# The feed-forward down weights of a hybrid decoder layer: eleven transfers of 1 MB instead of twenty-two of 512 KB

### What is the reference?

```python
    h = rms_norm(x, lp["g_ffn_pre"])
    gt, up = jnp.split(h @ lp["w_gate_up"], 2, axis=-1)
    f = (jax.nn.silu(gt) * up) @ lp["w_down"]
    x = x + rms_norm(f, lp["g_ffn_post"])
```

### What was edited?

The down weights go in pairs of 128-row slices. `PAIRED` lists the first slots of neighbouring pairs; each pair of loads takes the pair of slots whose later use is the earliest, waits for both loads that held them, and is one DMA of 1 MB that counts on the semaphore of the first slot. `place_loads` now returns the semaphore with its count, and a list of earlier loads.

```diff
+PAIRED = [0, 2, 4, 6, SLOTS, SLOTS + 2, SLOTS + 4, MIX_AT - 4, MIX_AT - 2, MIX_AT, MIX_AT + 2, AFTER_AT, AFTER_AT + 2]
...
     for i in range(N_LOADS):
+        if i >= B_DOWN:
+
+            if (i - B_DOWN) % 2:
+                continue
+            at = min(PAIRED, key=lambda n: (max(last[n], last[n + 1]), n))
+            before = [last[at], last[at + 1]]
+            uses[landed_by(at)] += 1
+            for j in range(2):
+                places.append((at + j, (landed_by(at), uses[landed_by(at)]), before))
+                last[at + j] = i + j
+            continue
...
-        places.append((at, uses[landed_by(at)], last[at]))
+        places.append((at, (landed_by(at), uses[landed_by(at)]), [last[at]]))
...
+    def slot_pair(b):
+
+        at = PLACES[b][0]
+        if at < SLOTS:
+            return w_slot[:, at:at + 2]
+        if at < SLOTS + MORE_SLOTS:
+            return w_more[:, at - SLOTS:at - SLOTS + 2]
+        if at >= AFTER_AT:
+            return (w_after if at > AFTER_AT else v_late)[:, :]
+        if at >= MIX_AT:
+            return w_mix[:, at - MIX_AT:at - MIX_AT + 2]
+        return (w_late if at < MIX_AT - INV_SLOTS else w_inv)[:, :]
...
             for i, (name, kind, k, c0, *width) in enumerate(LOADS):
-                at, uses, before = PLACES[i]
-                if before >= 0:
-
-                    sp.wait_ge(tile_done, before + 1)
-                    if before in SAMPLE_STEPS:
-                        sp.wait_ge(smp_step, SAMPLE_STEPS[before])
+                at, (lands, uses), before = PLACES[i]
+                if i >= B_DOWN and (i - B_DOWN) % 2:
+                    continue
+                if max(before) >= 0:
+
+                    sp.wait_ge(tile_done, max(before) + 1)
+                    steps = [SAMPLE_STEPS[n] for n in before if n in SAMPLE_STEPS]
+                    if steps:
+                        sp.wait_ge(smp_step, max(steps))
...
+                elif i >= B_DOWN:
+                    dst, src = slot_pair(i), A[name][0][P * k:P * k + 2 * P, :].rearrange("(s p) c -> p s c", s=2)
                 else:
...
-                sp.dma_start(dst, src).then_inc(w_landed[landed_by(at)], 16)
+                sp.dma_start(dst, src).then_inc(w_landed[lands], 16)
...
             def landed(b):
-                at, uses, _ = PLACES[b]
-                pe.wait_ge(w_landed[landed_by(at)], 16 * uses)
+                _, (lands, uses), _ = PLACES[b]
+                pe.wait_ge(w_landed[lands], 16 * uses)
```

More of the change, by code:

```diff
@@ L575, in _ @@
                     sp.dma_start(dst[:, first], src[:, first]).then_inc(first_landed[i], 16)
-                    rest.append((dst[:, last], src[:, last], at))
+                    rest.append((dst[:, last], src[:, last], lands))
                     if i == 2:
@@ L580, in _ @@
                             if n <= len(rest):
-                                dst, src, at = rest[n - 1]
-                                sp.dma_start(dst, src).then_inc(w_landed[landed_by(at)], 16)
+                                dst, src, lands = rest[n - 1]
+                                sp.dma_start(dst, src).then_inc(w_landed[lands], 16)
                     continue
-                sp.dma_start(dst, src).then_inc(w_landed[landed_by(at)], 16)
+                sp.dma_start(dst, src).then_inc(w_landed[lands], 16)
             sp.wait_ge(out_ready, 2)
@@ L1748, in sample_rows @@
                 for k in range(first, min(taken, last or taken)):
-                    at, uses, _ = PLACES[b + k]
-                    dve.wait_ge(w_landed[landed_by(at)], 16 * uses)
+                    _, (lands, uses), _ = PLACES[b + k]
+                    dve.wait_ge(w_landed[lands], 16 * uses)
                     if k == 0 and n >= 2:
```

### What does the profiler show before the change?

The page is one execution under the profiler, slowest core; times in us unless marked ns, Lnnn a source line. Parts: engine busy times, 40 slices in busy tenths (PEclk is TensorE's granted clock), DMA queues, the critical chain, the costliest instruction groups (busy, mean ns, idle before and its releaser), DMA issues.

```text
span 385.5 us, 7681 instructions; the slowest of 8 cores (381.6 to 385.5 us)
## 1 busy us (share of the span) xinstructions
PE 361.9 (94%) x3189; PEld 220.3 (57%) x3189; DVE 270.3 (70%) x605; ACT 107.8 (28%) x209; POOL 21.9 (6%) x32
## 2 busy tenths in 40 slices
PE   4899999999999999899999999999989899999865
PEld 3788988888444366557788785344554333343212
DVE  1439776676999988569932422798638997989972
ACT  2345443646218023412012301113332301011002
POOL 1020000000200045100000001000000000000000
PEclk9999999999999999999999999999999999999999
DMA  7998694122699660699999725999999999999961
GB/s 179 276 266 215 171 298 149 57 58 62 229 270 301 231 192 18 102 302 260 283 310 317 257 72 178 279 277 320 336 335 324 309 325 326 333 321 327 343 228 41
DMA packets 47267, 91.33 MB, mean 237 GB/s; under 512 B 3040, under 2 KB 27760, under 8 KB 46720
## 3 DMA queue, kind: packets, MB, share of 16 engines
q1 hardware_dynamic: 45600, 82.20, 70.1%
q0 software_dynamic: 1344, 8.06, 6.9%
q10 hardware_dynamic: 288, 0.58, 0.5%
HBM read 89.78 MB, written 1.05 MB: 236 GB/s over the span
## 4 chain that ended last, share of the span: by engine, by line
PE 70%; DVE 13%; DMA 8%; issue 4%; ACT 2%; SPq 1%; another core or an unknown queue 1%; DVEq 0%
PE ps L697 12%; PE ps L672 10%; PE ps L913 7%; PE ps L682 7%; DMA v_late<-in_w_down 5%; PE ps L713 5%; PE ps L917 4%; DVE smp_sum L1761 4%; PE ps L742 4%; DVE conv_y L1611 3%; DMA w_slot<-in_w_in 3%; PE ps L763 2%; PE ps L997 2%; PE ps L1028 2%; PE ps L930 1%
## 5 line engine op out<-in xcount | busy, mean ns | idle before, releaser
L672 PE MATMUL ps<-x_fm,w_slot 128*128 128x257 f32 x192 | 44.2, 382 | 0.0
L672 PEld LDWEIGHTS ps<-x_fm,w_slot 128*128 128x128 f32 x192 | 35.7, 189 | 6.2 <-issue 0.7
L742 PE MATMUL ps<-x_fm,w_slot 128*128 128x257 f32 x96 | 23.4, 404 | 7.1 <-DVE x_fm L1424 5.7
L742 PEld LDWEIGHTS ps<-x_fm,w_slot 128*128 128x128 f32 x96 | 19.3, 204 | 10.5 <-DVE x_fm L1424 5.7
L917 PE MATMUL ps<-w_slot,mem_fm 128*128 128x512 f32 (+1 forms) x64 | 24.8, 510 | 0.0
L913 PE MATMUL ps<-mem_fm,w_more 128*128 128x256 f32 x96 | 24.6, 394 | 0.0
L1611 DVE SCALAR_TENSOR_TENSOR conv_y<-glu_t,prm,conv_y 128x64 f32<-128x64 f32 x120 | 24.1, 276 | 0.0
L697 PE MATMUL ps<-w_slot,t_own 128*64 128x512 f32 (+1 forms) x88 | 20.3, 575 | 0.4 <-ACT t_own L1337 0.3
L913 PEld LDWEIGHTS ps<-mem_fm,w_more 128*128 128x128 f32 x96 | 17.1, 189 | 2.7
L1317 ACT ACTIVATE u_tok<-ps 64x512 f32<-64x512 f32 x8 | 4.7, 592 | 48.8 <-PE ps L1028 48.8
L1761 DVE SCALAR_TENSOR_TENSOR smp_sum<-w_more,t_smp,smp_sum 128x512 f32<-128x512 f32 x26 | 17.5, 746 | 0.0
(11 more groups left out here) (388 smaller groups left out, 700.2 us busy)
## 6 DMA issues: line engine op xcount, KB each, us to landing
w_slot<-in_w_in SPq DMA_DIRECT2D x27, 512.0 KB, 7.9
w_more<-in_w_gate_up SPq DMA_DIRECT2D x11, 512.0 KB, 14.1
w_early<-in_w_in SPq DMA_DIRECT2D x8, 512.0 KB, 8.3
w_slot<-in_w_gate_up SPq DMA_DIRECT2D x8, 512.0 KB, 16.7
w_slot<-in_w_down SPq DMA_DIRECT2D x7, 512.0 KB, 19.4
w_slot<-in_w_v SPq DMA_DIRECT2D x8, 384.0 KB, 5.0
w_more<-in_w_k SPq DMA_DIRECT2D x6, 512.0 KB, 12.6
w_more<-in_w_out SPq DMA_DIRECT2D x6, 512.0 KB, 14.7
```

The lines of the kernel that those rows point to most:

```text
L672: ins = mm(ps[:, bank + a, 0:HALF], w[:, k, :], x_fm[:, k, HALF * a:HALF * a + HALF], start=(k == 0), stop=(k == KT - 1))
L742: ins = mm(ps[:, bank + a, 0:HALF], w[:, k, :], x_fm[:, k, HALF * a:HALF * a + HALF], start=(k == 0), stop=(k == KT - 1))
```

### How fast was the old version?

| what | value |
|---|---|
| median of 3 runs | 392.09 us (388.79 to 392.73) |
| the profiled execution | 387.26 us, its span 385.5 us (core 3, the slowest) |
| spans of the cores | 381.6 to 385.5 us |
| PE busy | 361.9 us (94%) |
| DVE busy | 270.3 us (70%) |
| ACT busy | 107.8 us (28%) |
| moved by DMA | 91.33 MB, mean 237 GB/s |
| last issue of down weights | 357.13 us, landed after 19.16 us |
| issue of the output's store | 382.72 us |

### Did it help?

Change in run time: +0.38%.

| what | before | after |
|---|---|---|
| median of 22 runs | 390.83 us | 392.36 us |
| ratio to before | | 1.0038, 95% interval 1.0023 to 1.0054 |
| the profiled execution | 387.26 us (span 385.5 us, core 3) | 391.59 us (span 389.8 us, core 2) |
| DMA packets | 47267, 91.33 MB | 47091, 91.33 MB |

The changed kernel is slower by 1.5 us, 0.38%; the interval goes from +0.9 to +2.1 us. Medians here are of all runs, while ratios and their intervals leave out the runs in which one die showed a lower clock and ran longer. The two profiled executions differ by 4.3 us, far more than that, so their totals can't be subtracted. The last stage has to be read by itself.

What follows compares the result with a forecast made beforehand. The prediction took the DMA stream to bound the changed stretch and summed 392.09 + 1.08 - 0.5 = 392.7 us. Given the scatter of earlier runs it forecast slightly less, 392.3 us, range 388.8 to 395.6 us.

Steps and rivals of the forecast that it cites:

- The bound: Down product, 340 to 370 us: the core is bound by its DMA stream, busy all the time at 309 to 342 GB/s.
- The backlog: Last down-weight loads: slots free at 349.61 us, 7.5 us ahead of the old issue, so the stream ends where it ended.
- Granularity, +1.08 us: After the last landing TensorE has two slices to do instead of one, 1.08 us each: +1.08 us on the end.
- A tighter stream, -0.5 us: Down-weight transfers: fewer completions might tighten the stream by some 0.5 us, an estimate that no row prices.
- The rival of a slower stream: Down weights run at 309 instead of 340 GB/s, 37.3 instead of 33.9 us: about 396.6 us; slower by over 1%, chance 0.13.
- VectorE off the path: End of kernel: VectorE's last sum begins at 372.52 us, takes 1.41 us, and TensorE reads it only at 379.95 us.
- a stream quicker by a tenth: Down weights: faster by over 1% would need a stream a tenth quicker than any stretch shows; chance 0.09.

### Why was the prediction right, and which term of it missed?

The prediction was 392.3 us and most likely no change beyond 1%; measured were 392.36 us and +0.38%. The main cause of the slowdown is one more slice of TensorE's work behind the last landing: in the profiles it makes 0.83 us, of 1.5 us by the times.

- **The bound.** It said that the DMA stream bounds the last stage. That held: DMA share 0.99 to 1.01 from 340 to 370 us before and after, and TensorE waits for landings in both.
- **The backlog.** It said that waiting for the later of two freed slots would not delay the stream. That held: the last pair's slots were free at 351.58 us and it was issued at 358.00 us. The packets of the down weights took 39.57 us before and 39.68 us after, from the first to the last, and the last 11.5 MB of the stream 37.62 and 37.63 us (means of eight cores).
- **Granularity, +1.08 us.** Right in kind, a quarter too large. The time from the end of the last packet to the store's issue rose from 6.85 to 7.68 us, +0.83 us, on the mean of eight cores. The four matmuls of one slice alone show 1.08 us in the trace but the eight of two slices in a row 1.94 us, so a second slice adds 0.86 us. The term should have come from such a longer row. With the old transfers and only TensorE waiting for two slices at a time, that time was 7.67 us on the cores with a full clock. With the changed kernel's last pair sent as two transfers it was 6.89 us. This shows the cause of these 0.83 us from both sides.
- **A tighter stream, -0.5 us.** It took off half a microsecond for fewer completions. This is the step that failed. No row priced it, and the stream shows nothing of it (the last 11.5 MB took 37.62 and 37.63 us). The eleven completions that went away are 176 of 47267 packets. By the Trainium skill's page "DMA: Bandwidth & Descriptors", section "Bandwidth", transfers should be batched to 1 MiB or more for at least 75% of peak. Its table there is for transfers issued from GpSimd. The loads here are issued from SyncE into a backlog, and they show no gain from 512 KB to 1 MB: 330 GB/s before and 331 GB/s after on average from 340 to 370 us. That the neighbours in the backlog cover what each transfer costs by itself would explain it, but no run here tests that reason.
- **The rival of a slower stream.** It did not come: the last 11.5 MB were no slower in pairs. Its base was wrong too: it reckoned 33.9 us for them at the rate of a good stretch, and they took 37.62 us already before. For a gain of over 1% the prediction named a stream quicker by a tenth; by its own sum the stream would have to be 4.5 us shorter, an eighth of 37.62 us.
- **VectorE off the path.** Held: TensorE read VectorE's sum without a wait, at 384.30 us, only after its own last slices.
- **What is left.** 0.83 us is a little under the lower end of the timed interval (+0.9 to +2.1 us). With ten pairs and only the last sent as two transfers the kernel still timed at ratios to before of 1.0018 (0.9990 to 1.0045) and 1.0029 (0.9963 to 1.0095), and the changed one, run again beside it, at 1.0031 and 1.0025. None of these tells whether 0.7 us more comes from the pairs or from nothing. The difference of the first two profiles, 1.3 us ahead of the first down packet, is no sign of it: counted from the gate/up loads near 300 us to the last packet of weights, the same kernel profiled again came out 2.15 us shorter (73.15 against 75.30 us). On one chip that distance was 73.0 us on the mean of two profiles with single transfers and 72.9 us with pairs, but single profiles there differ by up to 0.85 us. This rest stays open.

The sum came to 392.7 us and was set lower by eye for the scatter of the runs. Taken as a difference, its +0.58 us was too small by 0.9 us: 0.5 us for the gain that did not come, and the open rest, with the granularity term 0.25 us too large on the other side. Counted from its own before, 392.3 us is only 0.2 us slower, 1.3 us short of the measured 1.5 us. That it lies within 0.1 us of the measured time is luck: the before came out 1.3 us lower with more runs (390.83 instead of 392.09 us).

### What carries over to other kernels?

In this stream, with the DMA engines busy from 340 to 370 us, transfers of 1 MB bought no bandwidth over 512 KB; a larger one only makes its first half wait for its second. Where such a stream ends the kernel, price the work left behind the last landing, and keep the last transfer small: in the profile, ten pairs and two single slices give back the 0.83 us (6.89 us behind the last packet instead of 7.68 us). The times are too scattered to show it. Take the price of one more slice from a row of several in sequence, not from a row of one.

### What did the runs show of the hardware?

- A long wait of TensorE can cost more than its slices. When TensorE stood idle for 8.49 us ahead of its last six slices, the granted clock fell to 0.50 (1.2 GHz) and two slices took 3.68 us instead of 1.94 us; the whole came to +6.6 us where the slices alone make 4.3 us. The Trainium skill's page "TensorE: Matmul & The Clock Gate", Part 1, has 1.2 GHz as the idle level and 2.4 GHz as the busy one; the trace agrees with the lower one at 0.50.
- With a granted clock of 0.81 the same last stage was bound by TensorE, not by DMA: on such a core the last data were there at 372.31 us and TensorE multiplied without a gap until 380.72 us. On a chip whose cores had mean clocks of 0.94 to 0.96, the kernel with the last pair as two transfers and the changed one took 81.53 and 81.69 us from the gate/up loads near 300 us to the store. What one gains or loses on the stream depends on the clock that a run gets.
- An issue can be held back although its slot is free. The changed kernel's last transfer needed 2.23 us to issue and 21.78 us from there to its landing, with its slots free 6.4 us earlier; before, 0.54 and 19.16 us. The issues near 302 us, ahead of the backlog, took 0.33 us each. On the profiled cores each issue from 341 us on found 8 transfers of 1 MB not yet landed in the changed kernel, the new one included, and 12 or 13 of 512 KB before: 8.4 MB against 6.3 to 6.8 MB. So a longer time from issue to landing is no sign of a slower stream: the last 11.5 MB took 37.62 and 37.63 us.
